# Recurrent gates in three rounded passes, one convolved tile, gate matrices loaded in front of the weight tiles

### What does this kernel compute?

```python
h = rms_norm(x, norm_g)
u = h @ w_in
xb, gate = u[..., :D_RNN], u[..., D_RNN:]
xb = causal_depthwise_conv(xb, conv_w, conv_b)
xblk = xb.reshape(bsz, seq, RNN_BLOCKS, RNN_BW)
r = sigmoid(einsum("bsnc,ncd->bsnd", xblk, w_rg).reshape(bsz, seq, D_RNN) + b_rg)
i = sigmoid(einsum("bsnc,ncd->bsnd", xblk, w_ig).reshape(bsz, seq, D_RNN) + b_ig)
log_a = -LRU_C * r * softplus(-lam)
a = exp(log_a)
bterm = sqrt(-expm1(2.0 * log_a)) * (i * xb)
_, hs = lax.associative_scan(_lin_combine, (a, bterm), axis=1)
y = hs * silu(gate)
return y @ w_out
```

### Which lines change?

The gates are computed with `three_passes` too. For that ScalarE rounds the block's gate matrices and convolved tile (`lift`) and VectorE subtracts (`lower`), into `r_h`, `r_l`, `xch` and `xcl`. The convolved tile is kept once, so the convolution of block b+1 (`front` of ScalarE, and `taps`, now a function of its own) stands behind the gates' reading and `bi` of block b. `a2` takes the place of `thr`, the mask that of `y`; the splits of x tile b+2 stand behind the convolution. The load of the gate matrices is issued ahead of the loads of the two weight tiles.

```diff
-    xc2 = d.enter_context(nc.sbuf_tensor("rnn_xc", [P, 2, S], F32))
-    thr, thi, a2, y = (sb(n) for n in "thr thi a2 y".split())
-    bi = thi
+    xc, thr, thi, y = (sb(n) for n in "xc thr thi y".split())
+    bi, a2 = thi, thr
+    xch, xcl = (sb(n, dt=F32R) for n in ("xch", "xcl"))
+    r_h, r_l = (sb(n, 2 * P, F32R) for n in ("rh", "rl"))
...
@@ SyncE
         for b in range(RNN_TILES):
+            if 1 <= b < last:
+                load_gates(b + 1)
             if b < last:
                 load_g(b + 2)
             if b < last - 1:
                 load_x(b + 3)
-            if 1 <= b < last:
-                load_gates(b + 1)
...
@@ TensorE
-            pe.wait_ge(s[f"r_in{b % 2}"], 16 * (b // 2) + 16)
-            pe.wait_ge(s["taps"], 3 * b + 3)
+            pe.wait_ge(s["lower"], 2 * b + 2)
             pe.wait_ge(s["thi"], b)
-            for n in range(2):
-                for g in range(2):
-                    w = slice(g * P, g * P + P)
-                    mm = pe.matmul(bank(gates[g], n), r_w[:, b % 2, w], bank(conv_x(b), n), start=True, stop=True)
+            for g in range(2):
+                w = slice(g * P, g * P + P)
+                for n in range(2):
+                    mm = three_passes(pe, bank(gates[g], n), r_h[:, w], r_l[:, w], bank(xch, n), bank(xcl, n),
+                                      True, True)
...
@@ ScalarE
-            if b >= 2:
-                act.wait_ge(s["bi"], b - 1)
-            act.activation(conv_x(b), u[:, 3:S + 3], ACT.Identity, scale=col("conv_w", 30 + b),
+            if b:
+                act.wait_ge(s["bi"], b)
+            act.activation(xc[:, :], u[:, 3:S + 3], ACT.Identity, scale=col("conv_w", 30 + b),
                            bias=col("conv_b", b)).then_inc(s["conv"], 1)
+        def lift(b):
+            act.wait_ge(s[f"r_in{b % 2}"], 16 * (b // 2) + 16)
+            act.activation(r_h[:, :], r_w[:, b % 2, :], ACT.Copy).then_inc(s["lift"], 1)
+            act.wait_ge(s["taps"], 3 * b + 3)
+            act.activation(xch[:, :], xc[:, :], ACT.Copy).then_inc(s["lift"], 1)
         front(0)
+        lift(0)
...
             if b < last:
                 split_hi(act, k, g_tile(b + 1))
-                front(b + 1)
-                split_hi(act, k, x_tile(b + 2))
...
             act.wait_ge(s["rg_done"], b + 1)
-            act.activation(thr[:, :], gates[0], ACT.Tanh, scale=0.5, bias=col("b_rg", b)).then_inc(s["thr"], 1)
             if b:
                 act.wait_ge(s["scan"], b)
+            act.activation(thr[:, :], gates[0], ACT.Tanh, scale=0.5, bias=col("b_rg", b)).then_inc(s["thr"], 1)
             act.activation(thi[:, :], gates[1], ACT.Tanh, scale=0.5, bias=col("b_ig", b)).then_inc(s["thi"], 1)
+            if b < last:
+                front(b + 1)
...
             act.activation(a2[:, :], a[:, :], ACT.Square).then_inc(s["a2"], 1)
+            if b < last:
+                split_hi(act, k, x_tile(b + 2))
+                lift(b + 1)
...
@@ VectorE
+        def lower(b):
+            dve.wait_ge(s["lift"], 2 * b + 2)
+            dve.tensor_tensor(r_l[:, :], r_w[:, b % 2, :], as_f32(r_h[:, :]), ALU.subtract).then_inc(s["lower"], 1)
+            dve.tensor_tensor(xcl[:, :], xc[:, :], as_f32(xch[:, :]), ALU.subtract).then_inc(s["lower"], 1)
         front(0)
+        taps(0)
+        lower(0)
         constants()
...
                 split_lo(dve, k, g_tile(b + 1))
                 front(b + 1)
-                split_lo(dve, k, x_tile(b + 2))
...
-            dve.scalar_tensor_tensor(out=bi[:, :], in0=thi[:, :], scalar=1.0, in1=conv_x(b),
+            dve.scalar_tensor_tensor(out=bi[:, :], in0=thi[:, :], scalar=1.0, in1=xc[:, :],
                                      op0=ALU.add, op1=ALU.mult).then_inc(s["bi"], 1)
             if b == last:
                 for q in range(4, ahead.count):
                     ahead.low(dve, q)
+            else:
+                taps(b + 1)
...
             dve.scalar_tensor_tensor(out=t[:, :], in0=a2[:, :], scalar=1.0, in1=t[:, :],
                                      op0=ALU.add, op1=ALU.mult).then_inc(s["v"], 1)
+            if b < last:
+                split_lo(dve, k, x_tile(b + 2))
+                lower(b + 1)
```

More of the change, by code:

```diff
@@ L939, in rglru @@
     s = k.sems("rnn", "row mask triu half r_in0 r_in1 rg_done edge conv taps sg tg thr thi a t a2 v root bi bt "
-                      "scan y stored dlink mag e lam_sum lam g_front")
+                      "scan y stored dlink mag e lam_sum lam g_front lift lower")
     def sb(name, cols=S, dt=F32):
@@ L951, in rglru @@
     dw = d.enter_context(nc.sbuf_tensor("rnn_decay", [P, 7, RNN_TILES], F32))
-    mask, prod = sb("mask", 2 * QG), sb("prod", 64)
+    mask, prod = y[:, 0:2 * QG], sb("prod", 64)
     block = Stage()
@@ L964, in col @@
         return k.vec[:, VEC[name] + b:VEC[name] + b + 1]
-    def conv_x(b):
-        return xc2[:, b % 2, :]
     @block.sync
@@ L982, in load_gates @@
             if b >= 2:
-                sp.wait_ge(s["rg_done"], b - 1)
+                sp.wait_ge(s["lower"], 2 * b - 2)
             sp.dma_start(r_w[:, b % 2, :], k.stream[3 * b + 2][:, 0:2 * P]).then_inc(s[f"r_in{b % 2}"], 16)
@@ L1084, in _ @@
             act.wait_ge(s["a"], b + 1)
+            act.wait_ge(s["t"], b + 1)
             act.activation(a2[:, :], a[:, :], ACT.Square).then_inc(s["a2"], 1)
+            if b < last:
+                split_hi(act, k, x_tile(b + 2))
+                lift(b + 1)
             if b == last - 1:
@@ L1131, in front, with taps @@
                               ).then_inc(k.acc_free[x.slot], 1)
+        def taps(b):
             dve.wait_ge(s["conv"], b + 1)
@@ L1134, in front @@
             for tap in (2, 1, 0):
-                link(dve.scalar_tensor_tensor(out=conv_x(b), in0=u[:, tap:tap + S], scalar=col("conv_w", 10 * tap + b),
-                                              in1=conv_x(b), op0=ALU.mult, op1=ALU.add))
+                link(dve.scalar_tensor_tensor(out=xc[:, :], in0=u[:, tap:tap + S], scalar=col("conv_w", 10 * tap + b),
+                                              in1=xc[:, :], op0=ALU.mult, op1=ALU.add))
         dve.memset(u[:, 0:3], 0.0).then_inc(s["edge"], 1)
```

### What did one profiled run look like?

The page is one execution under the profiler, slowest core; times in us unless marked ns, Lnnn a source line. Parts: engine busy times, 40 slices in busy tenths (PEclk is TensorE's granted clock), DMA queues, the critical chain, the costliest instruction groups (busy, mean ns, idle before and its releaser), DMA issues. The chain is left out here.

```text
span 2604.0 us, 32719 instructions
## 1 busy us (share of the span) xinstructions
PE 2470.3 (95%) x12285; PEld 2046.1 (79%) x12285; DVE 1605.4 (62%) x2886; ACT 1197.0 (46%) x2167; POOL 191.5 (7%) x114
## 2 busy tenths in 40 slices
PE   7999899989999999899999999999899998999987
PEld 5777687877888777788888888888678786888876
DVE  6676766335655547666666666652666665888874
ACT  4554533224444444455555654432445434555542
POOL 0000021000000043000000000000122120000012
PEclk9999999999999999999999999999899999999998
DMA  3222321222221331111111011233344421111133
GB/s 132 81 75 87 126 89 57 73 88 82 65 92 55 114 109 57 41 41 41 34 41 41 26 40 41 97 129 139 130 153 144 132 81 37 41 32 48 49 118 113
DMA packets 89688, 206.56 MB, mean 79 GB/s; under 512 B 7120, under 2 KB 39760, under 8 KB 88528
## 3 DMA queue, kind: packets, MB, share of 16 engines
q1 hardware_dynamic: 89552, 204.72, 24.0%
HBM read 163.73 MB, written 40.96 MB: 79 GB/s over the span
## 5 line engine op out<-in xcount | busy, mean ns | idle before, releaser
L197 PE MATMUL acc<-operand_hi,w_hi 128*128 128x512 f32 x1878 | 762.0, 406 | 44.1 <-DVE w_lo L192 19.9
L199 PE MATMUL acc<-operand_hi,w_lo 128*128 128x512 f32 x1878 | 740.4, 394 | 0.0
L198 PE MATMUL acc<-operand_lo,w_hi 128*128 128x512 f32 x1878 | 739.5, 394 | 0.0
L197 PEld LDWEIGHTS acc<-operand_hi,w_hi 128*128 128x128 f32 x1878 | 357.3, 190 | 124.4 <-DVE w_lo L192 22.0
L199 PEld LDWEIGHTS acc<-operand_hi,w_lo 128*128 128x128 f32 x1878 | 356.5, 190 | 77.8
L198 PEld LDWEIGHTS acc<-operand_lo,w_hi 128*128 128x128 f32 x1878 | 357.4, 190 | 71.2 <-issue 3.6
L192 DVE TENSOR_TENSOR w_lo<-w_raw,w_hi 128x1024 fp32r<-128x1024 f32 (+1 forms) x209 | 234.6, 1123 | 187.1 <-ACT w_hi L186 185.4
L186 ACT ACTIVATE w_hi<-w_raw 128x1024 fp32r<-128x1024 f32 (+1 forms) x209 | 202.4, 969 | 287.0 <-PE aux L199 155.4
L197 PE MATMUL aux<-operand_hi,w_hi 128*128 128x512 f32 x602 | 246.8, 410 | 23.8 <-DVE w_lo L192 9.0
L199 PE MATMUL aux<-operand_hi,w_lo 128*128 128x512 f32 x602 | 237.9, 395 | 0.0
L198 PE MATMUL aux<-operand_lo,w_hi 128*128 128x512 f32 x602 | 237.8, 395 | 0.0
(11 more groups left out here) (424 smaller groups left out, 4175.6 us busy)
## 6 DMA issues: line engine op xcount, KB each, us to landing
w_raw<-in_stream SPq DMA_DIRECT2D x209, 512.0 KB, 3.6
ssd_e<-cs_scratch SPq DMA_DIRECT2D x8, 1024.0 KB, 7.3
g_scratch<-ssd_work SPq DMA_DIRECT2D x12, 512.0 KB, 2.9
ssd_xbc<-g_scratch SPq DMA_DIRECT2D x8, 768.0 KB, 5.5
y_scratch<-rnn_y SPq DMA_DIRECT2D x10, 512.0 KB, 2.6
out_a_raw<-y_scratch SPq DMA_DIRECT2D x20, 256.0 KB, 4.3
resid<-in_x SPq DMA_DIRECT2D x8, 512.0 KB, 8.4
g_scratch<-mlai_g SPq DMA_DIRECT2D x8, 512.0 KB, 2.9
```

The source lines that it names most:

```text
L197: pe.matmul(out, w_hi, x_hi, start=first, stop=False)
L198: pe.matmul(out, w_hi, x_lo, start=False, stop=False)
L199: return pe.matmul(out, w_lo, x_hi, start=False, stop=last)
```

### How fast was the old version?

| what | value |
| --- | --- |
| time, median of 3 runs | 2606.91 us (2606.51 to 2610.33) |
| profiled execution: time / span | 2605.84 us / 2604.0 us |
| PE busy | 2470.3 us (95%) |
| PEld busy | 2046.1 us (79%) |
| DVE busy | 1605.4 us (62%) |
| ACT busy | 1197.0 us (46%) |
| share of the DMA queue q1 | 24.0% |
| recurrent layer, 48 to 268 us: PE busy | 220 of 220 us |
| the 25 us behind it, 268 to 293 us: PE busy | 17.89 us |

### Did it help?

Run time stayed within half a per cent, up by 0.31%.

The changed kernel takes 2615.45 us (median of 12 runs, 2609.88 to 2621.99) against 2606.93 us (12 runs, 2601.6 to 2610.33): a ratio of 1.0031, 95% interval 1.0022 to 1.0041. It is slower by about 8.5 us. The profiled execution took 2613.64 us.

What follows compares the result with a forecast made beforehand. The prediction took TensorE to bound the ten blocks. It summed +5.5 us at the first blocks, -1 us in blocks 1 to 7 and +3.5 us at the end to +8 us: 2614 us, range 2604 to 2623.

Steps and rivals of the forecast that it cites:

- The gates: Each block's gates on TensorE: twelve rounded passes take 2.7 us instead of 3.4, saving 0.7 us per block, 7 us in all.
- The split of the next x tile: Low split of x tile b+2, behind the chain after the gates: a wait of 0.5 us or so per block.
- Blocks 0 and 1: Start of the layer: `lift` and `lower` ahead of the constants, then x tile 2's late split, cost 5 to 6 us.
- At the end: Block 8: `v`, root, scan and `y` come 4 to 5 us later, delaying the output product: 4 us less 0.7.
- the sum of 8 us: Whole kernel: +5.5 at the first blocks, -1 in blocks 1 to 7, +3.5 at the end, giving 2614 us.
- The strongest rival: Chain fits under gate tile, first block has slack: TensorE keeps 7 us, 2600 us; faster by over 0.2% given 0.12.

### Why was the prediction right?

The main cause of the loss is the single convolved tile: it puts convolution, taps and the split of the next x tile in one chain behind the reading of the gates. With fp32 gates kept and only the tile made single, with the order that this forces, the kernel took 2615.97 us, as slow as the changed kernel (2615.45). In the traces the layer, from the gates of block 0 to the last wait of TensorE for an operand of the output product, takes 235.46 us before, 241.99 us in the changed kernel and 243.49 us with only the tile made single. With three passes kept and two tiles again it takes 235.93 us.

The medians alone show the return less clearly. With three passes and two tiles the kernel took 2611.67 us, which gives back under half of the loss; with block 0's `lower` moved behind the constants besides, it took 2606.28 us, the time of before (2606.93). The traces put the difference between these two outside the layer, and its cause stays open.

Point by point:

- The gates were to shrink from 3.4 us to 2.7 per block. They take 2.77 us. Right: with three passes and two tiles the blocks stand 24.58 us apart, against 25.25 before.
- The split of the next x tile was to miss the end of the gate tile, about 11.1 us of chain (the listed lengths add up to 11.0) and 0.3 us until TensorE runs against 10.9 us, by 0.5 us. Measured: the chain runs from 236.09 to 247.17, TensorE loses 0.52 us per block, and the blocks stand 25.13 us apart, 0.12 us closer than before. Right, and the one tile alone gives 25.78 us, 0.53 more than before.
- Blocks 0 and 1 were to cost 5 to 6 us, from `lift` and `lower` ahead of the constants and the late split of x tile 2. Measured 2.8 us: waits of 0.8 and 2.1 us as printed, 3.4 us by start distances, less 0.7 of shorter gates. The mechanism was there, and moving `lower` behind the constants took 1.4 us off the distance between the two blocks' gates (1.1 net of a new wait ahead of them), but the term was twice too big: that VectorE is late there was read from a count of waits, and how late was an estimate without the times of block 0. VectorE's rows there have the constants ending at 50.5 us in the kernel before.
- At the end `y` of block 8 was to come 4 to 5 us later and the output product with it, 3.5 us net of 0.7 for shorter gates (4 less 0.7, set down as 3.5). From the gates of block 8 to the end of `y`, 16.9 us became 21.2, and the last operand wait ended 4.5 us later. The mechanism was right, the size 1 us short. With the order of before in block 8 alone, 3.0 us of this came back in the trace.
- Not foreseen: the layer loses 6.5 us in the profiled execution and the medians differ by 8.5. The rest lies in unchanged code, where TensorE is at 1.2 GHz after some waits in one execution and not in another. That the sum of 8 us came out closer than its parts is luck: the term of block 0 was some 2.7 us too big, that of the end 1 us too small, and about 2 us came from outside the layer.

The strongest rival, that the chain just fits under the gate tile and TensorE keeps the 0.7 us per block, 7 us in all, failed by half a microsecond per block.

### What carries over to other kernels?

Giving up a second buffer can turn two streams of work into one chain: add up the chain from the event that frees the buffer, and set it against the work that hides it (here 11.3 against 10.9 us), before counting what the freed memory buys. A saving on the busy engine is worth only what its next operand's producer can follow, and the last turn of a loop needs its own sum, since what waits there is the next stage. Compare distances between like events within one execution where medians differ by less than the executions do among themselves.

### What did the runs show of the hardware?

TensorE's clock after a short wait is not the same from one execution to the next. After a wait of 2.9 us in unchanged code the kernel before ran on at 2.4 GHz (granted clock 1.00 over the next 13 us) and the changed kernel at 1.2 GHz for 13 starts (0.51 over the next 6 us), a difference of 2.8 us; after a wait of 2.1 us for x tile 2, in the changed kernel and in the same kernel with the order of before in block 8, the second lost 1.6 us so and the first nothing. The Trainium skill, TensorE: Matmul & The Clock Gate, section The HAM clock gate, says of the start of a kernel that the number of slow matmuls varies between runs of one and the same kernel; these traces, of different kernels with the same code at that place and in the middle of the run, show a like variation, 13 slow starts or none. Twelve runs of one kernel spread over 2609.88 to 2621.99 us, so a single pair of executions can't show an effect of 2 us.
